# A GLA and convolution trunk on eight cores: attention order moved across tile borders, weight loads in pieces, final scaling split over ScalarE and Pool

## The chip, the cores and the metric

One Trainium2 chip, all eight cores, each with one program and its own data: one prompt sequence of 2048 tokens and 16 of the 128 sample tokens. The cores exchange nothing. The metric is the device time of the slowest core in microseconds (us).

## The reference

A residual trunk of two layers, d_model 1024, and a final RMSNorm:

```
layer 0:  h = rmsnorm(x);  q, k, v, g, a_low, hb, gate_b, gate_c, z = h @ w_in
          log_a = logsigmoid(a_low @ w_gate_up + b) / 16
          S_t = diag(a_t) S_(t-1) + k_t^T v_t;   o_t = q_t S_t        (4 heads, 128 x 256 states)
          o = rmsnorm(o) * silu(g);   y = gate_b * dwconv3(gate_c * hb) * silu(z)
          x = x + concat(o, y) @ w_out
layer 1:  h = rmsnorm(x);  a, a_gate, z = h @ w_in + b_in;  u = a * sigmoid(a_gate)
          y = silu(layernorm(dwconv31(u))) * silu(z);   x = x + y @ w_out + b_out
out:      rmsnorm(x) * final_norm_g, and the new states
```

The prompt starts from zero states. Each sample token starts from its own state of 4 x 128 x 256 numbers, which is read, updated and written back.

## The kernel before

Every engine has its own instruction list, written out by hand in program order: `pe_*` for TensorE, `dve_*` for VectorE, `act_*` for ScalarE, `pool_*` for GpSimd (Pool), `sp_*` for the DMA queue of SyncE. Waits on semaphores tie the lists together, and an instruction that waits holds everything behind it on its engine. Eight PSUM banks are handed out in a fixed order (`r5`, `r8`, `rz`): a matmul group waits until the last reader of its bank is done (`is_free`), a reader waits for `is_full`.

There are three stages.

- **P1** (to about 265 us): RMSNorm of x, transposes, and the short-convolution half of layer 0.
- **P2** (to about 669 us): 16 tiles of 128 tokens through the attention half. In tile t, TensorE does `pe_low(t+1)` (the low-rank gate code, L717), `pe_sc(t)` (scores, L773), `pe_h1(t-2)` (transposes for layer 1, L856), `pe_la(t+1)` (L727), the sample state products (`pe_state`, L880 and L891, tiles 0 to 7), `pe_o(t)` (L787, L789), and then projections for tile t+1 among which stands `pe_b(t+1)` (the running sum of log_a, L733 and L736). The tile ends with `pe_omT(t)` (L812) and the two output halves, `pe_out_y` (L823) and `pe_out_o` (L831). VectorE answers with `dve_low` (bias and copy of the code into the one buffer aaug, L1522), `dve_sc` (masked scores, L1540), `dve_om` (L1564) and `dve_out` (residual add, L1586). ScalarE has, at the head of the tile, `act_x1(t-1)` (squares, Ln and Exp for the RMSNorm of the tile before, L1245 to L1249), then `act_front1(t+1)` (Exp and Ln that make la, L1166 and L1169), `act_v(t+1, 0)`, `act_front2(t+1)`, `act_onorm(t)` (L1202 to L1209), the casts of sample states for the second `pe_state` (`act_cast`, L1236), `act_S` and `act_g` (Silu). Exp and Ln share one table of ScalarE; Silu needs another, so each tile has two table loads.
- **C** (to the end): layer 1 and the final norm. For each of eight channel blocks c, `pe_cproj` (L983) makes u, which goes to DRAM (ud, L474) and comes back in another layout (X, eight DMAs at L479) for the convolution matmuls `pe_conv` (L998). Pool builds the tap matrices (L640, 64 of them, g = 0 to 63) and issues the loads of the weights Wz and Woc. SyncE also loads the rows of x back (xo[q], L491) and writes the convolution's result (yd, L499). Then come `pe_z` (L1030), the LayerNorm (`dve_ln`, `act_sl`, and Pool's product ycT, L669), `pe_cout` (L1054), the residual `dve_add` (L1799), and per group of 128 rows q = 0 to 15 the final norm: `act_sq` and `act_fin` (L1341 to L1348) make rstd2, `dve_fin` (L1805) does the scaling and the weight product in one instruction, `sp_out` writes.

Pool loads the two weights in bursts:

```python
            if g == 31:
                ...
                for c in range(8):
                    pool.dma_start(out=Wz[:, c], in_=D["w_z"][c]).then_inc(S("wz_in"), 16)
            if g == 47:
                ...
                pool.dma_start(out=Woc, in_=D["w_oc"]).then_inc(S("woc_in"), 16)
```

Of the kernel before, what the change touches and what calls it, by code (L numbers as in the profile page):

```python
# [56 lines left out]
def build_nc():  # L57
# [218 lines left out]
    for key in (("a", 16), ("la", 16), ("a", 0), ("la", 0), ("q", 16), ("k", 16), ("b", 0), ("bl", 0), ("q", 0), ("k", 0),  # L276
                ("v", 16), ("pt", 16), ("pt2", 16), ("tqk", 0), ("v0", 0), ("v1", 0), ("us", 0), ("us", 1), ("up", 0)):
        r5(key)
    for t in range(16):
# [183 lines left out]
    def sp_C():  # L463
# [7 lines left out]
        for c in range(9):  # L471
            if c < 8:
# [159 lines left out]

    def pool_C():
# [1394 lines left out]
```

## Time and profile before

| what | value |
|---|---|
| time, median of 3 runs | 979.86 us (979.64 to 981.11) |
| the profiled execution: time, span of its slowest core | 981.23 us, 980.1 us |
| spans of cores 0 to 7 | 980.1, 964.1, 963.5, 970.5, 972.6, 965.1, 966.8, 975.3 us |
| busy on core 0: PE, DVE, ACT, POOL | 886.8, 534.1, 459.5, 231.7 us |
| PE waits of core 0 in P2 and C | see the rows below |

The profiled execution's time lies 1.13 us over the span of its slowest core, and 1.37 us over the median of the three runs. All rows are of core 0, the slowest, where they do not name another. An idle time in brackets is counted from the modelled end of the instruction before; matmuls overlap, so that the engine could in truth have issued somewhat earlier than that end.

### The profile page before, as it was taken

What the parts mean: (1) busy time and instruction counts of PE and PEld (TensorE: products, weight loads), DVE (VectorE), ACT (ScalarE), POOL (GpSimd) and SP (SyncE); (2) the same over time, 40 slices, a digit from 0 to 9 for tenths busy, and PEclk for the clock granted to TensorE, in tenths of its full rate; (3) what the DMA queues carried; (4) which work ended last, traced back from release to release, by engine and by line L of the source; (5) the groups of instructions that cost most, each with busy time, mean ns of one, the idle gap of its engine ahead of it and who ended that gap; (6) DMA issues with size and microseconds to landing.
All of it is one profiled execution on the core that took longest, in us unless ns stands there. A gap on an engine that the chain in (4) does not pass through costs nothing.

```text
span 980.1 us, 17802 instructions; the slowest of 8 cores (963.5 to 980.1 us)
## 1 busy us (share of the span) xinstructions
PE 886.8 (90%) x5635; PEld 479.4 (49%) x5695; DVE 534.1 (54%) x980; ACT 459.5 (47%) x941; POOL 231.7 (24%) x230
## 2 busy tenths in 40 slices
PE   1899999999789899999999999989999969998995
PEld 1555555555444444444444444445555636554542
DVE  3677656565536455555544444444344533447887
ACT  4554222222246456556555555542333413665673
POOL 2000100000111222222101111223545736725440
PEclk9999999999989999999999999999999989999998
DMA  8991399500044433333301111195365884554385
GB/s 232 237 178 27 41 174 169 91 1 1 26 107 137 140 130 130 130 129 130 108 22 44 43 45 44 44 181 153 110 214 141 204 203 159 154 136 141 88 309 218
DMA packets 64727, 121.73 MB, mean 124 GB/s; under 512 B 6767, under 2 KB 41087, under 8 KB 63453
## 3 DMA queue, kind: packets, MB, share of 16 engines
q1 hardware_dynamic: 51357, 75.76, 24.3%
q0 software_dynamic: 13280, 44.83, 22.6%
q8 instruction: 49, 0.80, 0.3%
q14 instruction: 41, 0.34, 0.1%
HBM read 109.42 MB, written 40.57 MB: 153 GB/s over the span
## 4 chain that ended last, share of the span: by engine, by line
PE 67%; ACT 11%; DMA 8%; issue 6%; DVE 5%; SPq 2%; POOL 1%; ACTq 0%; DVEq 0%; POOLq 0%; another core or an unknown queue 0%
PE ps L696 19%; PE ps L755 12%; PE ps L983 8%; PE ps L1030 5%; PE ps L823 5%; PE ps L831 5%; PE ps L1054 4%; DMA glas<-sb_s0r 2%; PE ps L998 2%; DMA sb_cc<-ud 2%; DMA sb_rr<-x 2%; DMA ud<-sb_cc 2%; ACT sb_rr L1134 1%; ACT L1247 1%; ACT sb_xn L1245 1%
## 5 line engine op out<-in xcount | busy, mean ns | idle before, releaser
L696 PE MATMUL ps<-sb_hT,sb_Wsc 128*128 128x416 bf16 (+1 forms) x1280 | 226.2, 340 | 1.2 <-DVE sb_hT L1454 1.2
L755 PE MATMUL ps<-sb_rr,sb_hT 128*128 128x512 bf16 x747 | 174.5, 385 | 1.3 <-issue 0.3
L696 PEld LDWEIGHTS ps<-sb_hT,sb_Wsc 128*128 128x128 bf16 x1280 | 125.7, 98 | 100.4 <-issue 4.1
L755 PEld LDWEIGHTS ps<-sb_rr,sb_hT 128*128 128x128 bf16 x768 | 75.1, 99 | 86.5 <-issue 7.4
L983 PE MATMUL ps<-sb_hT,sb_rr 128*128 128x416 bf16 (+1 forms) x640 | 113.0, 338 | 0.7 <-DVE sb_cc L1722 0.7
L640 POOL TENSOR_TENSOR sb_cc<-sb_cc 128x640 bf16<-128x640 f32 x64 | 79.3, 1275 | 67.7 <-PE ps L998 67.6
L983 PEld LDWEIGHTS ps<-sb_hT,sb_rr 128*128 128x128 bf16 x640 | 62.0, 98 | 49.4 <-issue 0.8
L569 POOL DMA_DIRECT2D sb_s0r<-sgla x32 | 22.6, 708 | 236.1 <-DVE sb_yT L1493 140.8
L1245 ACT ACTIVATE sb_xn<-sb_xt 128x1024 bf16<-128x1024 f32 x16 | 16.9, 1056 | 118.8 <-PE ps L856 100.7
L1722 DVE SCALAR_TENSOR_TENSOR sb_cc<-ps,sb_smalls,sb_cc 128x416 bf16<-128x416 f32 (+1 forms) x40 | 37.8, 948 | 51.6 <-ACT sb_cc L1367 51.5
L823 PE MATMUL ps<-sb_Wob,sb_yT 128*128 128x512 bf16 x252 | 61.9, 387 | 0.2
L1367 ACT ACTIVATE sb_cc<-ps,sb_smalls 128x416 f32<-128x416 f32 (+1 forms) x40 | 24.2, 604 | 78.5 <-PE ps L983 78.5
L831 PE MATMUL ps<-sb_rr,sb_omTf 128*128 128x512 bf16 x245 | 57.3, 380 | 0.6
L1586 DVE TENSOR_TENSOR sb_xt<-ps,sb_xt 128x512 f32<-128x512 f32 x32 | 22.1, 692 | 62.5 <-PE ps L831 62.5
L1030 PE MATMUL ps<-sb_hT,sb_rr 128*128 128x512 bf16 x249 | 55.5, 379 | 0.6 <-issue 0.3
L1148 ACT ACTIVATE sb_szb<-ps 128x416 f32<-128x416 f32 (+1 forms) x40 | 20.6, 514 | 74.5 <-PE ps L696 74.5
L1479 DVE SCALAR_TENSOR_TENSOR sb_tb<-sb_ub,sb_smalls,sb_tb 128x416 f32<-128x416 f32 (+1 forms) x40 | 25.8, 645 | 48.9 <-ACT sb_tb L1150 48.9
L998 PE MATMUL ps<-sb_cc 128*128 128x256 bf16 x320 | 42.3, 283 | 8.6 <-DMA sb_cc<-ud 8.6
L626 POOL TENSOR_TENSOR sb_xt<-sb_xt,sb_s0r 128x512 f32<-128x512 f32 x14 | 17.5, 1265 | 135.4 <-DVE sb_xn L1595 135.4
L1146 ACT COPY sb_rr<-ps 128x416 f32<-128x416 f32 (+1 forms) x40 | 20.0, 500 | 60.4 <-PE ps L696 57.4
L1054 PE MATMUL ps<-sb_rr,sb_cc 128*128 128x512 bf16 x187 | 43.0, 390 | 3.4 <-POOL sb_cc L669 2.7
L1556 DVE SCALAR_TENSOR_TENSOR sb_Ut<-sb_Ut,sb_dec,ps 128x256 f32<-128x256 f32 x60 | 26.0, 477 | 31.9 <-PE ps L798 31.7
(258 smaller groups left out, 1371.6 us busy)
## 6 DMA issues: line engine op xcount, KB each, us to landing
sb_rr<-x SPq DMA_DIRECT2D x16, 512.0 KB, 17.6
sb_xt<-x SPq DMA_DIRECT2D x16, 512.0 KB, 3.7
sb_s0r<-sgla POOLq DMA_DIRECT2D x32, 256.0 KB, 3.0
glas<-sb_s0r POOLq DMA_DIRECT2D x32, 256.0 KB, 3.0
x1d<-sb_xt SPq DMA_DIRECT2D x16, 512.0 KB, 2.6
yd<-sb_cc SPq DMA_DIRECT2D x64, 128.0 KB, 4.1
sb_cc<-yd SPq DMA_DIRECT2D x32, 256.0 KB, 4.2
sb_Wsc<-w_sc POOLq DMA_DIRECT2D x7, 1024.0 KB, 30.5
```

Of the source, the lines that this page charges most:

```text
L640: pool.tensor_tensor(out=Wcv[g % 8].rearrange("k m (p c) -> k (m p) c", p=8), in0=eye16.rearrange("k (o c) -> k o c", o=1).broadcast_to([1 ...
L696: mm = pe.matmul(bk(key)[:, :n], Wsc[c % 5][:, g, kc, :], hT[:, kc, 416 * b:416 * b + n], start=(kc == 0), stop=(kc == 7))
L755: mm = pe.matmul(bk((nm, t))[:nt(t), :], hT[:, kc, col0(t):col0(t) + nt(t)], WG[nm][:, kc, :], start=(kc == 0), stop=(kc == 7))
L823: pe.matmul(bk(key)[:], yT[:, c, col0(t):col0(t) + 128], Wob[:, c, n * 512:(n + 1) * 512], start=(c == 0), stop=False)
L831: mm = pe.matmul(bk(key)[:], omTf[:, kc * 128:(kc + 1) * 128], Wot[:, kc, n * 512:(n + 1) * 512], start=False, stop=(kc == 7))
L983: mm = pe.matmul(bk(key)[:, :n], Wab[c][:, kc, g, :], hT[:, kc, 416 * b:416 * b + n], start=(kc == 0), stop=(kc == 7))
L998: mm = pe.matmul(bk(key)[:, 256 * i:256 * (i + 1)], Wcv[g % 8][:, m, :], X[c % 2][:, g % 8, 4 - m:260 - m], start=(m == 0), stop=(m == 4))
L1030: mm = pe.matmul(bk(key)[:], Wz[:, c, kc, :], hT[:, kc, 1024 * h + 512 * j:1024 * h + 512 * (j + 1)], start=(kc == 0), stop=(kc == 7))
L1054: mm = pe.matmul(bk(key)[:], ycT[b][:, c, 128 * p:128 * (p + 1)], Woc[:, c, n * 512:(n + 1) * 512], start=(c == 0), stop=(c == 7))
L1245: act.activation(out=xn1[:], in_=xt[t % 2][:], func=AF.Square, accum_out=ssq1[:, t:t + 1]).then_inc(S("act_ssq1"), 1)
L1556: ins = dve.scalar_tensor_tensor(out=Ut[:, h, :], in0=Ut[:, h, :], scalar=dec[(t - 1) % 3][:, h:h + 1], in1=pd, op0=ALU.mult, op1=ALU.add)
L1722: dve.scalar_tensor_tensor(out=uc[c % 2][:, :, 52 * b:52 * b + np_ // 8], in0=pa[:, :np_].rearrange("k (n p) -> k p n", p=8), scalar=bias, ...
```

## The change

- **P2 order.** `low(t+2)` and `sc(t+1)` move from the head of the next tile to the end of tile t, between the two output halves, on TensorE and VectorE alike; `low(1)` and `sc(0)` go ahead of the loop. The bank order stays what it was. On ScalarE `act_front1(t+1)` moves ahead of `act_x1(t-1)`, and the two casts of tiles 0 to 7 ahead of `act_onorm`.
- **Loads in C.** Wz's eight loads are issued one behind each tap matrix g = 16 to 23, where they were a burst behind g = 31. Woc's one load becomes eight, behind g = 27, 31, ..., 55. The loads of xo[q] are moved: q = 1 alone at c = 4, then two each at c = 5, 6 and 7 (before: two each at c = 4, 5 and 6 and one at c = 7).
- **Final norm of q = 0 to 11.** `dve_fin(q)` is dropped; ScalarE scales in place by rstd2 (`act_xo`), and Pool multiplies by the weight (`pool_fin`). q = 0 to 3 stand among the LayerNorm's third block, q = 4 to 11 behind Pool's last ycT product and, on ScalarE, between the squares. q = 12 to 15 stay with VectorE.
- **Samples' root.** The two instructions that make the samples' rstd2 move from behind `act_fin` of q = 11 to behind that of q = 9.

```diff
@@ pe_P2 (dve_P2 has the same move) @@
+        pe_low(1)
+        pe_sc(0)
         for t in range(16):
             nx = t < 15
-            if nx:
-                pe_low(t + 1)
-            pe_sc(t)
...
             pe_out_o(t, 0)
+            if t < 14:
+                pe_low(t + 2)
+            if nx:
+                pe_sc(t + 1)
             pe_out_o(t, 1)
@@ act_P2 @@
             nx = t < 15
+            if nx:
+                act_front1(t + 1)
             if t > 0:
                 act_x1(t - 1)
...
             if nx:
-                act_front1(t + 1)
                 act_v(t + 1, 0)
                 act_front2(t + 1)
+            if t < 8:
+                act_cast(4 * t + 2)
+                act_cast(4 * t + 3)
             act_onorm(t)
             if t == 9:
                 act_onorm_s()
-            if t < 8:
-                act_cast(4 * t + 2)
-                act_cast(4 * t + 3)
@@ sp_C, pool_C @@
-                for q in range(max(0, 2 * c - 7), min(8, 2 * c - 5)):
+                for q in ((0,), (1,), (2, 3), (4, 5), (6, 7))[c - 3] if c >= 3 else ():
...
-            if g == 31:
+            if g == 15:
                 pool.wait_ge(*is_full(("g0", 15)))
                 pool.wait_ge(*is_full(("g1", 15)))
-                for c in range(8):
-                    pool.dma_start(out=Wz[:, c], in_=D["w_z"][c]).then_inc(S("wz_in"), 16)
-            if g == 47:
                 for n in range(2):
                     pool.wait_ge(*is_full(("out%d" % n, 15)))
-                pool.dma_start(out=Woc, in_=D["w_oc"]).then_inc(S("woc_in"), 16)
+            if 16 <= g < 24:
+                pool.dma_start(out=Wz[:, g - 16], in_=D["w_z"][g - 16]).then_inc(S("wz_in"), 16)
+            if 24 <= g < 56 and g % 4 == 3:
+                pool.dma_start(out=Woc[:, g // 4 - 6], in_=D["w_oc"][:, g // 4 - 6]).then_inc(S("woc_in"), 16)
...
                 pool.tensor_tensor(out=ycT[b][:, c, :], ...).then_inc(S("pool_ycT"), 1)
+                if b == 2 and c % 2:
+                    pool_fin(c // 2)
+        for q in range(4, 12):
+            pool_fin(q)
@@ new @@
+    def pool_fin(q):
+        if q == 0:
+            pool.wait_ge(S("fg_in"), 16)
+        pool.wait_ge(S("act_xo"), q + 1)
+        pool.tensor_tensor(out=xo[q], in0=xo[q], in1=fgbc, op=ALU.mult).then_inc(S("pool_fin"), 1)
+    def act_xo(q):
+        act.wait_ge(S("act_r2"), 1 if q < 4 else 2 if q < 8 else q - 5)
+        act.activation(out=xo[q], in_=xo[q], func=AF.Copy, scale=rstd2[:, q:q + 1]).then_inc(S("act_xo"), 1)
@@ sp_out @@
-        sp.wait_ge(S("dve_fin"), q + 1)
+        if b < 3:
+            sp.wait_ge(S("pool_fin"), q + 1)
+        else:
+            sp.wait_ge(S("dve_fin"), q - 11)
@@ act_C @@
             act_sl(2, 2 * i + 1)
+            act_xo(i)
...
         for i in range(4):
+            if i < 2:
+                act_xo(4 + 2 * i)
+                act_xo(5 + 2 * i)
             act_sq(8 + i)
             act_fin(2 + i, 8 + i, 9 + i)
+            if i == 1:
+                (the samples' Ln and Exp, moved up from behind the loop)
+            if i > 1:
+                act_xo(4 + 2 * i)
+                act_xo(5 + 2 * i)
@@ dve_C @@
-        for i in range(4):
-            dve_fin(i)
-            dve_ln(2, 2 * i)
-            dve_ln(2, 2 * i + 1)
+        for i in range(8):
+            dve_ln(2, i)
...
             dve_add(2, i)
-            if i % 2:
-                dve_fin(4 + i // 2)
...
-            if i % 2:
-                dve_fin(8 + i // 2)
-        for i in range(3):
-            dve_fin(12 + i)
+            if i in (4, 6):
+                dve_fin(10 + i // 2)
+        dve_fin(14)
```

## Rows read from the trace of the kernel before

**Rows 1.** Cores: span, mean granted TensorE clock.

```profile
core 0: 980.1 us, clock 0.977
...
core 7: 975.3 us, clock 0.982
```

**Rows 2.** Waits of PE, core 0: us in total, times, longest.

```profile
PE ps L998 <- DMA sb_cc<-ud: 8.6, 1, 8.6
PE ps L891 <- ACT sb_snr L1236: 8.0, 8, 3.2
PE ps L727 <- DVE sb_aaug L1522: 6.1, 12, 1.1
PE ps L733 <- ACT sb_la L1169: 4.3, 7, 1.0
```

**Rows 3.** PE's timeline, tile 10: start, us, instructions [idle before <-releaser].

```profile
531.99 0.61 PE L856 MATMUL ps<-sb_identb,sb_xn 128*128 128x128 bf16 x8
...
537.32 0.38 PE L733 MATMUL ps<-sb_la,sb_trib 128*128 128x512 bf16 x1 [0.50 <-ACT sb_la L1169]
...
537.85 8.79 PE L755 MATMUL ps<-sb_rr,sb_hT 128*128 128x512 bf16 x39
...
554.84 0.61 PE L856 MATMUL ps<-sb_identb,sb_xn 128*128 128x128 bf16 x8
```

**Rows 4.** ScalarE's timeline, head of tile 10.

```profile
533.92 1.28 ACT L1247 ACT_TABLE_LOAD   x1
...
535.71 0.58 ACT L1166 ACTIVATE ps<-ps 128x512 f32<-128x512 f32 x1
536.38 0.69 ACT L1169 ACTIVATE sb_la<-ps,sb_one_t 128x512 bf16<-128x512 f32 x1
```

**Rows 5.** VectorE's timeline, tile 10: the gated outputs.

```profile
544.90 1.74 DVE L1564 SCALAR_TENSOR_TENSOR sb_om<-ps,sb_rso,sb_sghr 128x256 bf16<-128x256 f32 x4 [0.84 <-ACT sb_sghr L1225]
```

**Rows 6.** PE's timeline, heads of tiles 3 and 4, which have sample states.

```profile
363.61 0.61 PE L856 MATMUL ps<-sb_identb,sb_xn 128*128 128x128 bf16 x8
...
387.90 0.61 PE L856 MATMUL ps<-sb_identb,sb_xn 128*128 128x128 bf16 x8
```

**Rows 7.** L998 by source, cores 0 and 2: ns min/median/max, first and last start.

```profile
L998 PE MATMUL ps<-sb_cc x320: 269/273/421, 697.7 to 855.2; 128*128 128x256 bf16 x160
...
L998 PE MATMUL ps<-sb_cc x320: 269/273/284, 690.9 to 838.5; 128*128 128x256 bf16 x160
```

**Rows 8.** Pool's and SP's timelines, stage C, and L474's landing times.

```profile
748.68 4.31 POOL L647 DMA_DIRECT2D sb_rr<-w_z  x8
...
788.78 0.60 POOL L651 DMA_DIRECT2D sb_rr<-w_oc  x1
...
791.16 13.57 SPq L499 DMA_DIRECT2D yd<-sb_cc  x8
...
DMA to landing us min/median/max: 2.6/2.6/10.9
```

**Rows 9.** VectorE's, ScalarE's, Pool's and SP's timelines, the end.

```profile
911.06 2.24 DVE L1805 SCALAR_TENSOR_TENSOR sb_rr<-sb_rr,sb_rstd 128x1024 f32<-128x1024 f32 x1
...
970.60 3.67 DVE L1805 SCALAR_TENSOR_TENSOR sb_rr<-sb_rr,sb_rstd 128x1024 f32<-128x1024 f32 x3
974.19 1.41 DVE L1886 SCALAR_TENSOR_TENSOR sb_rr<-sb_rr,sb_rstd 128x512 f32<-128x512 f32 x2
...
948.99 1.06 ACT L1341 ACTIVATE sb_cc<-sb_hT 128x1024 bf16<-128x1024 f32 x1
...
950.62 0.20 ACT L1348 ACTIVATE sb_rstd<-sb_rstd 128x1 f32<-128x1 f32 x1
...
946.26 1.27 POOL L669 TENSOR_TENSOR sb_hT<-sb_cc 128x512 bf16<-128x512 f32 x1 [0.78 <-DVE sb_hT L1799]
...
971.18 2.11 SPq L525 DMA_DIRECT2D ys<-sb_xos  x4
```

**Rows 10.** Pool's groups by form: busy us, mean ns.

```profile
L631 POOL TENSOR_TENSOR sb_rr<-sb_rr 128x1024 f32<-128x1024 f32 x8 | 19.1, 2406 | 0.0
```

More of the change, by code:

```diff
@@ L276, in build_nc @@
     for key in (("a", 16), ("la", 16), ("a", 0), ("la", 0), ("q", 16), ("k", 16), ("b", 0), ("bl", 0), ("q", 0), ("k", 0),
-                ("v", 16), ("pt", 16), ("pt2", 16), ("tqk", 0), ("v0", 0), ("v1", 0), ("us", 0), ("us", 1), ("up", 0)):
+                ("v", 16), ("pt", 16), ("pt2", 16), ("tqk", 0), ("v0", 0), ("v1", 0), ("us", 0), ("us", 1), ("up", 0), ("a", 1), ("sc", 0)):
         r5(key)
@@ L325, in build_nc @@
         r5(("out1", t))
+        if t < 14:
+            r5(("a", t + 2))
+        if nx:
+            r5(("sc", t + 1))
     for st in range(9):
@@ L526, in sp_C @@
         for n in range(2):
-            sp.wait_ge(S("dve_fin"), 16 + n)
+            sp.wait_ge(S("dve_fin"), 4 + n)
             sp.dma_start(out=rows(D["y"], 3, 3)[:, 512 * n:512 * (n + 1)], in_=xo[15][:, 512 * n:512 * (n + 1)]).then_inc(S("out_last"), 16)
@@ L968, in pe_P2 @@
             pe_out_o(t, 0)
+            if t < 14:
+                pe_low(t + 2)
+            if nx:
+                pe_sc(t + 1)
             pe_out_o(t, 1)
@@ L1059, in pe_cout_b @@
         if b == 0:
-            pe.wait_ge(S("woc_in"), 16)
+            pe.wait_ge(S("woc_in"), 16 * 8)
         for p in range(4):
@@ L1285, in act_P2 @@
             nx = t < 15
+            if nx:
+                act_front1(t + 1)
             if t > 0:
@@ L1421, in act_C @@
         for i in range(4):
+            if i < 2:
+                act_xo(4 + 2 * i)
+                act_xo(5 + 2 * i)
             act_sq(8 + i)
             act_fin(2 + i, 8 + i, 9 + i)
-        act.wait_ge(*is_full(("xq", 1)))
-        act.activation(out=rstd2[:, 16:17], in_=bk(("xq", 1))[:, 0:1], func=AF.Ln, scale=1.0 / 1024, bias=eps_r[:, 0:1]).then_inc(*reads_out(("xq", 1)))
-        act.wait_ge(*is_read(("xq", 1)))
-        act.activation(out=rstd2[:, 16:17], in_=rstd2[:, 16:17], func=AF.Exp, scale=-0.5).then_inc(S("act_r2s"), 1)
+            if i == 1:
+                act.wait_ge(*is_full(("xq", 1)))
+                act.activation(out=rstd2[:, 16:17], in_=bk(("xq", 1))[:, 0:1], func=AF.Ln, scale=1.0 / 1024, bias=eps_r[:, 0:1]).then_inc(*reads_out(("xq", 1)))
+                act.wait_ge(*is_read(("xq", 1)))
+                act.activation(out=rstd2[:, 16:17], in_=rstd2[:, 16:17], func=AF.Exp, scale=-0.5).then_inc(S("act_r2s"), 1)
+            if i > 1:
+                act_xo(4 + 2 * i)
+                act_xo(5 + 2 * i)
         for i in range(3):
@@ L1657, in dve_P2 @@
         dve_tqk(0)
+        dve_low(1)
+        dve_sc(0)
         for t in range(16):
             nx = t < 15
-            if nx:
-                dve_low(t + 1)
-            dve_sc(t)
             if t >= 2:
@@ L1704, in dve_P2 @@
             dve_out(t, 0)
+            if t < 14:
+                dve_low(t + 2)
+            if nx:
+                dve_sc(t + 1)
             dve_out(t, 1)
@@ L1801, in dve_fin @@
     def dve_fin(q):
-        if q == 0:
+        if q == 12:
             dve.wait_ge(S("fg_in"), 16)
-        dve.wait_ge(S("act_r2"), 1 if q < 4 else 2 if q < 8 else q - 5)
+        dve.wait_ge(S("act_r2"), q - 5)
         dve.scalar_tensor_tensor(out=xo[q], in0=xo[q], scalar=rstd2[:, q:q + 1], in1=fgbc, op0=ALU.mult, op1=ALU.mult).then_inc(S("dve_fin"), 1)
```

3 lines of the change are left out of this document (removed).

## Prediction, made before the changed kernel ran

> **What bounds the kernel now.** First the cores: core 0 sets the time with 980.1 us, 4.8 more than core 7 [rows 1]. Then the waits of TensorE, since the page shows it busy for 886.8 of 980.1 us: only what shortens its list or its waits can move the time, up to the tail. Of its waits those that the change touches are one of 8.6 us for X in stage C, and in P2 those at L891, L727 and L733, 18.4 us together [rows 2]; that view has smaller ones at L736 and L787 which have the same causes. Then one P2 tile on TensorE, ScalarE and VectorE, to see what the waits hang on; then stage C's DMA issues; last the tail, where TensorE has ended and VectorE's last instructions set the end [rows 9].
>
> **P2, tiles 8 to 14.** A tile without sample states runs from one L856 to the next in 22.85 us [rows 3]. Its own matmuls are ten groups of eight with 512 columns, which issue at (8.79 - 0.38) / 39 = 0.216 us each [rows 3], 17.3 us, and some 8,200 further columns, at the same pace 3.5 us, with 0.1 for the four one-column ones: 20.9 us. So about 1.9 us is waiting. It has one cause: `low` and `sc` are issued behind the last output group, and VectorE copies them only behind its last residual add; la comes late, and ScalarE makes la (L1166, L1169) only behind `act_x1` with its table load. With the move VectorE does both copies while `pe_out_o(t, 1)` runs (8 x 0.216 = 1.7 us for two short copies; that is the cover), and `pe_la` issues right behind L856.
>
> A new chain takes the place: `act_front1` now comes first after Silu, so the table load stands in it. Count from L856, H: the transposes take 0.44, la 0.38 (done at H+0.8), ScalarE loads from H+0.9, Exp H+2.2, Ln H+2.9 (1.3 us from load to the next function and 0.67 from Exp to Ln [rows 4]). From Ln's start to L733 it was 537.32 - 536.38 = 0.94 us [rows 3, 4], so b can issue at H+3.8. TensorE's own work ahead of b is 0.44 + 0.23 + 0.87 + 0.22 + 1.73 = 3.5. A wait of 0.3 is left. Behind it ScalarE does x1 (1.75 us without its load), v, eb, enb and is at `act_onorm` at H+6.7, against H+6.9 before (mostly no gain), so om is out of VectorE at about H+14.6, as now (544.90 + 1.74 - 531.99 = 14.65 [rows 3, 5]). TensorE now reaches `omT`, which needs om, at H+16.7; without the waits and with low and sc gone from the head it reaches it at H+15.1. The cover of ScalarE's chain shrinks from 2 us to about 0.5. Everything queued behind x1 on ScalarE (v, eb, enb, onorm) has its reader later than this. Gain per tile 1.9 - 0.3 - 0.1 = 1.5 us, seven tiles: 10.5. Tiles 12 and 13, where x1 of the samples stands ahead of la too, waited longest at L733 (1.0 [rows 2]): 0.8 more.
>
> **P2, tiles 0 to 7.** From L856 to L856 it is 24.29 us [rows 6]; the tile's own work is the 20.9 plus two state steps, by the gaps between starts in the same timeline 22.6. `pe_state`'s second half waits on the casts (L891, 8 times, 8.0 [rows 2]), as four squares, Ln and Exp stand before them; with the casts first they end near H+7.9, and L891 is due at H+8.6. la is covered here, as one state step stands ahead of b. Gain 1.7 us, tiles 2 to 7: 10.2. Tile 0 gives the 0.8 of its cast. Tile 1 gives nothing on core 0: its 3.2 us [rows 2] is a sample state that the DMA brings late, and the cast now makes ScalarE wait for it with onorm behind it. I take 1.5 us off for new short waits on banks (the first state product needs the bank of `out1`, which VectorE frees about when TensorE comes). Tile 15 is bound by ScalarE's chain to om, nothing. P2 in all: 10.5 + 0.8 + 10.2 + 0.8 - 1.5 = 20.8 us. Bounds: 12 (half the waits come back) and 26 (all of them go, tile 1 too).
>
> Here a page speaks against the change. The trace shows 1.3 us from load to function and nothing more [rows 4]. The Trainium skill (ScalarE: Activation LUTs, What ACT_TABLE_LOAD costs) has each switch cost a drain on top, some 2.7 us in all. By that rule la would be 1.4 us later and om, behind two loads, 2.8 us later, and P2 would gain about nothing: 969 us of span by the sum below. The last rival gives the mechanism a price.
>
> **Stage C's loads.** Pool issues 8 loads of Wz within 4.31 us at 748.68 and all of Woc at 788.78 [rows 8]. Behind the first burst one ud write lands after 10.9 us instead of 2.6, and behind the second SyncE needs 13.57 us to issue eight yd writes [rows 8]; so X of block 5 comes 8.6 us late [rows 2] and TensorE restarts cold. The whole loss: from the first L998 to the last it is 157.5 us on core 0 and 147.6 on core 2, which has no such wait, so 9.9 us [rows 7]. In pieces, Woc is two parts per block of 20 us, a quarter of the burst. Wz's eight parts now spread over some 14 us of block 2 (each 1.24 us of tap matrix and 0.54 of issue), and that block has no xo load. Its ud write may take 5 instead of 2.6 us; X then lands near 12 us into the block and is due at 20. So the stall goes: 9.9 us. Bounds: 0 (it turns up elsewhere) and 9.9. Pool's issue time itself is nothing: it waits for the convolutions with several us per block to spare. The xo rows move one block later and are used no sooner than a block after.
>
> **The final norm.** For q = 0 to 3 TensorE is at z, 12 groups of 1.73 us; ScalarE has 4 x 1.06 more by the Square of the same width [rows 9], inside its idle time, and Pool 4 x 2.4 more [rows 10]: 8 x 1.3 + 9.6 = 20 of some 21 us until sl of the fourth block begins. Both are hidden by z and the second cout block, and cover gone would cost a few us. VectorE is freed of 1.28 to 2.24 us each [rows 9].
>
> The tail. Pool ends its last ycT at 947.5; then eight products of 2.4 us [rows 10], the first when ScalarE has scaled q = 4 at 950.1: 950.2 + 19.2 = 969.4, or 971 where VectorE's last scalings collide with it (2.24 instead of 1.28 [rows 9]). ScalarE from 949.0: eight scalings of 1.0, seven squares with Ln and Exp of 1.74 (948.99 to 950.62 and the start of the next [rows 9]), 0.45 for the samples: 969.5, and 2.6 more for q = 15 split in halves with its Identity: 972.1, or 973 with VectorE's waits for q = 12 and 13. Before, that was 971.0. VectorE then has only q = 14 (done by then) and the two halves: to 974.5, where before three scalings and the halves ran from 970.60 to 975.6 [rows 9]. SyncE still has the samples' four writes in front (2.11 us [rows 9]) and ends its issues 1 to 1.5 us sooner. I take 1.2 us gained; bounds: 3 lost (Pool and VectorE slow each other on every product) and 2 gained. The samples' root comes sooner, where its matmul is already done; nothing waits for it, 0.
>
> By the Trainium skill (SBUF — State Buffer, two separate sides) a VectorE instruction with two SBUF inputs and a Pool instruction shut each other out for their whole length; the 2.24 us agree. At the tail that would put two or three products behind one another, some 2 us, inside the bounds above.
>
> **The sum.** 980.1 - 20.8 - 9.9 - 1.2 = 948.2 us of span for core 0, with the 1.13 around it 949.3 us, and less the 1.37 by which the profiled execution lay over the median: 948 us. Core 7 with P2's and the tail's gain alone comes to 975.3 - 20.8 - 1.2 = 953.3 [rows 1], so it sets the time only if X stays late there.
>
> **Rivals.** (1) The forecast, 943 to 953: chance 0.62. (2) A load still delays X on some core, in block 2 or 3 for Wz or later for Woc. For it: block 2 is nearly filled with transfers; against: 8 us of margin. Price up to 9.9, time 953 to 959: 0.13. (3) ScalarE becomes the bound of P2: its cover at om is only 0.5 us, and any 0.8 us more on its chain takes back half the gain: 956 to 962. For it: the arithmetic above; against: its old place at H+6.9 is kept. 0.13. (4) More than forecast: the late sample state of tile 1 clears as well (3.2 us and a cold restart), and no bank waits: 938 to 943: 0.07. (5) The change does not do what it says, P2's waits come back whole and X's too: 978 to 980: 0.01. (6) Slower: the table load holds ScalarE longer than the 1.3 us shown, twice per tile. Against the cover of 0.5 and the 1.5 gained it must add 2 us per tile to eat P2's gain, and 0.75 more (11.1 / 15) to eat stage C's too; from 2.8 us per tile on the kernel is slower. At 4 us per tile it would be 980 + 15 x 1.2 = 998; 2.8 gives 978 to 982. For it: the load is now on the path of la, where it was not; against: the same load took 1.3 us before. 0.04. The page on ScalarE named above would put the kernel at this break-even point.
>
> **How the numbers follow.** The time is that of case 1. The range holds cases 1 and 4 and most of 2 and 3: 939 to 961. About 0.2% (2 us) is what a measurement of this kernel tells from none. Faster: cases 1 to 4 and a part of 5 and 6, 0.96; same 0.02; slower 0.02.
>
> **What would show it.** L727 and L787 gone from TensorE's waits, L733 at 0.3 us in tiles 8 to 14 and absent before; L891 only in tile 1; L856 to L856 near 21.3 and 22.6 us; a table load ahead of L1166 and none at `act_x1`; no L998 wait for X; ud landing within 5 us; VectorE's last half at 1 to 2 us sooner against TensorE's last matmul. A wait of TensorE at omT on VectorE's om in every tile would show case 3. The forecast is wrong if X is late in block 2, or if omT waits.

## The result, and the profile of the changed kernel

The changed kernel took 975.03 us (median) beside 979.99 us for the kernel before, measured in turn on one chip: ratio 0.9947, 95% interval 0.9934 to 0.9961. It gained 5 us where 32 were forecast; 975 lies outside the range of 939 to 961. Some executions, of either kernel, fall into a slower state in which the cores of one die show a lower granted clock; all ratios leave these out.

The cores' spans, which answer to [rows 1]:

```profile
core 0: 972.1 us, clock 0.976
...
core 3: 976.1 us, clock 0.975
...
core 5: 962.0 us, clock 0.983
...
core 7: 963.4 us, clock 0.981
```

Core 0 fell by 8.0 us, core 7 by 11.9; core 3 now sets the time. TensorE's waits on core 0 answer to [rows 2] (in total, times, longest):

```profile
PE ps L1001 <- DVE sb_cc L1757: 5.8, 3, 2.6
PE ps L827 <- DVE sb_om L1596: 5.4, 1, 5.4
PE ps L770 <- ACT sb_sghr L1243: 5.2, 8, 1.0
PE ps L1016 <- DMA sb_cc<-ud: 5.0, 1, 5.0
PE ps L906 <- ACT sb_snr L1254: 4.0, 2, 3.4
...
PE ps L895 <- DVE sb_xt L1618: 3.1, 7, 0.7
```

L1016, L906, L742 and L748 are the old L998, L891, L727 and L733. The last two have left the top of the list, L906 remains in two tiles only, and the wait for X is 5.0 instead of 8.6. Three groups are new: L770 (the projections) for the Silu, L895 (part of a slab product, as the sample state products of `pe_state` are called here) for the residual add, and L1001 (the convolution's projection) for VectorE's L1757. The tiles of P2 show where the first two stand. This is tile 4 on TensorE, from head to head; it answers to [rows 6]:

```profile
387.75 0.61 PE L871 MATMUL ps<-sb_identb,sb_xn 128*128 128x128 bf16 x8
...
388.96 0.39 PE L895 MATMUL ps<-sb_vS,sb_kms 32*128 32x256 bf16 x4 [0.39 <-DVE sb_xt L1618]
...
397.00 0.40 PE L906 MATMUL ps<-sb_snr,sb_qaM 128*32 128x256 bf16 x4
...
401.54 1.89 PE L770 MATMUL ps<-sb_rr,sb_hT 128*128 128x512 bf16 x8 [0.58 <-ACT sb_sghr L1243]
...
411.62 0.61 PE L871 MATMUL ps<-sb_identb,sb_xn 128*128 128x128 bf16 x8
```

From head to head it is 23.87 us where [rows 6] has 24.29. The casts no longer hold L906. The eight matmuls at 401.54 are `v1` of the next tile. These banks are handed out five in turn (`r5`), so `v1` gets the one taken five uses earlier; with the uses `pd`, `pd`, `k` and `g1` between, that is g0's, and only the Silu at the end of ScalarE's chain frees it. Tile 10, without slabs, answers to [rows 3], on TensorE and then on ScalarE:

```profile
527.00 0.61 PE L871 MATMUL ps<-sb_identb,sb_xn 128*128 128x128 bf16 x8
...
531.62 0.38 PE L748 MATMUL ps<-sb_la,sb_trib 128*128 128x512 bf16 x1
...
549.14 0.61 PE L871 MATMUL ps<-sb_identb,sb_xn 128*128 128x128 bf16 x8
```

```profile
527.90 1.28 ACT L1184 ACT_TABLE_LOAD   x1 [8.40 <-PE ps L742]
529.20 0.58 ACT L1184 ACTIVATE ps<-ps 128x512 f32<-128x512 f32 x1
...
533.95 0.41 ACT L1220 ACTIVATE sb_om<-ps 128x256 bf16<-128x256 f32 x1
```

With H for the tile's first L871, the new chain runs nearly as laid out: load at H+0.9, the norm at H+6.95, b at H+4.6 without a wait. In tile 8, which has no step for the samples ahead of b, b issues at H+3.8 as forecast (487.05 less 483.24). From load to Exp it is 1.30 us, as in [rows 4].

In stage C, block 4 (VectorE, Pool, TensorE, core 0):

```profile
764.99 4.64 DVE L1782 TENSOR_TENSOR sb_cc<-sb_cc 128x480 f32<-128x480 f32 x1
...
770.30 0.95 DVE L1757 SCALAR_TENSOR_TENSOR sb_cc<-ps,sb_smalls,sb_cc 128x416 bf16<-128x416 f32 x1
```

```profile
761.22 4.96 POOL L651 TENSOR_TENSOR sb_cc<-sb_cc 128x640 bf16<-128x640 f32 x4
766.13 0.59 POOL L662 DMA_DIRECT2D sb_rr<-w_oc  x1
766.74 2.35 POOL L635 TENSOR_TENSOR sb_rr<-sb_rr 128x1024 f32<-128x1024 f32 x1
```

```profile
771.39 7.09 PE L1001 MATMUL ps<-sb_hT,sb_rr 128*128 128x416 bf16 x32 [2.59 <-DVE sb_cc L1757]
```

L1782 is the samples' tap product, a VectorE product of two SBUF operands. In the kernel before it takes at most 1.29 us on core 0; here, in blocks 4 and 5, 4.64. It ends 0.54 us after Pool's row sum. L1757, queued behind it, empties TensorE's next bank late, and TensorE waits 2.59 us and restarts slowly (32 matmuls in 7.09 us, where the pace of 8.61 us for 48 nearby gives 5.7). The same again at 795.43. The kernel before had the same neighbours, but VectorE got in ahead of the row sum (Pool, then VectorE):

```profile
759.08 9.89 POOL L640 TENSOR_TENSOR sb_cc<-sb_cc 128x640 bf16<-128x640 f32 x8 [6.09 <-PE ps L998]
768.93 2.77 POOL L631 TENSOR_TENSOR sb_rr<-sb_rr 128x1024 f32<-128x1024 f32 x1
```

```profile
768.38 1.11 DVE L1747 TENSOR_TENSOR sb_cc<-sb_cc 128x480 f32<-128x480 f32 x1
```

X is now late in block 2, where Wz's pieces are issued (TensorE, then the landing of the ud writes, core 0; compare [rows 8]):

```profile
732.83 2.29 PE L1016 MATMUL ps<-sb_cc 128*128 128x256 bf16 x10 [4.98 <-DMA sb_cc<-ud]
```

```profile
DMA to landing us min/median/max: 2.6/2.7/7.1
```

The end of the program, VectorE and Pool, beside [rows 9]:

```profile
958.60 1.73 DVE L1840 SCALAR_TENSOR_TENSOR sb_rr<-sb_rr,sb_rstd 128x1024 f32<-128x1024 f32 x1 [1.56 <-ACT sb_rstd L1372]
...
961.45 2.17 DVE L1840 SCALAR_TENSOR_TENSOR sb_rr<-sb_rr,sb_rstd 128x1024 f32<-128x1024 f32 x1
963.54 0.68 DVE L1834 TENSOR_TENSOR sb_rr<-ps,sb_rr 128x512 f32<-128x512 f32 x1
...
965.82 1.41 DVE L1916 SCALAR_TENSOR_TENSOR sb_rr<-sb_rr,sb_rstd 128x512 f32<-128x512 f32 x2 [0.41 <-ACT sb_rstd L1472]
```

```profile
952.07 10.47 POOL L642 TENSOR_TENSOR sb_hT<-sb_hT,sb_rr 128x1024 f32<-128x1024 f32 x4 [0.55 <-ACT sb_hT L1365]
```

TensorE's last product ends at 959.99, VectorE at 967.23: 7.2 us behind it, where before it was 975.60 less 968.69, 6.9. VectorE's scaling of q = 13 meets a Pool product, takes 2.17 instead of 1.27, and stands ahead of the last add (L1834), which starts 3.55 us behind the end of TensorE's last product, where before it was 0.1 (968.80 less 968.69).

By stretches of the program, on all cores (us; P2 is from TensorE's last projection of P1 to its first of the convolution, stage C from there to the first z matmul, tail from the start of the last output product to the end of the span):

| kernel | P2 | stage C | z to last product | tail |
|---|---|---|---|---|
| before, core 0 | 405.9 | 165.8 | 134.0 | 11.8 |
| before, other cores | 399.7 to 403.6 | 155.1 to 162.9 | 133.2 to 134.2 | 11.8 to 11.9 |
| changed, core 0 | 396.0 | 168.2 | 132.6 | 12.5 |
| changed, other cores | 391.5 to 396.4 | 161.7 to 169.7 | 133.4 to 133.7 | 12.3 to 12.4 |

P2 gained 9.9 us on core 0 and 3.9 to 10.1 elsewhere; the mean of the eight cores went from 401.9 to 394.6 us, 7.3 less. The shortest stage C of any core went from 155.1 to 161.7 us.

### The profile page after: what moved, and what is told of

Its sections match the earlier page's. It is cut to its first block, busy times and chain, and to the rows that moved or that the text cites. A ratio compares the mean times of both kernels' runs of the same rounds, so it can differ in the third digit from the quotient of the medians.

```text
span 976.1 us, 17894 instructions; the slowest of 8 cores (962.0 to 976.1 us)
## 1 busy us (share of the span) xinstructions
PE 895.3 (92%) x5695; PEld 479.6 (49%) x5695; DVE 525.3 (54%) x968; ACT 468.5 (48%) x953; POOL 262.7 (27%) x249
## 4 chain that ended last, share of the span: by engine, by line
PE 69%; ACT 12%; DMA 6%; DVE 5%; issue 5%; SPq 1%; POOL 1%; ACTq 0%; DVEq 0%; POOLq 0%
PE ps L711 19%; PE ps L770 10%; PE ps L1001 9%; PE ps L1048 6%; PE ps L846 5%; PE ps L1072 5%; PE ps L838 5%; PE ps L1016 3%; DMA glas<-sb_s0r 2%; DMA sb_rr<-x 2%; ACT sb_rr L1152 1%; DMA sb_cc<-ud 1%; ACT sb_om L1220 1%; ACT sb_xn L1263 1%; DVE sb_cc L1782 1%
## 5 line engine op out<-in xcount | busy, mean ns | idle before, releaser
L770 PE MATMUL ps<-sb_rr,sb_hT 128*128 128x512 bf16 x768 | 178.3, 386 | 4.9 <-ACT sb_sghr L1243 4.9
L1001 PE MATMUL ps<-sb_hT,sb_rr 128*128 128x416 bf16 (+1 forms) x640 | 116.7, 344 | 5.9 <-DVE sb_cc L1757 5.9
L770 PEld LDWEIGHTS ps<-sb_rr,sb_hT 128*128 128x128 bf16 x768 | 74.5, 99 | 93.5 <-issue 16.4
L1001 PEld LDWEIGHTS ps<-sb_hT,sb_rr 128*128 128x128 bf16 x640 | 62.9, 99 | 57.5 <-issue 10.7
L573 POOL DMA_DIRECT2D sb_s0r<-sgla x32 | 22.6, 708 | 240.7 <-DVE sb_yT L1525 140.8
L1757 DVE SCALAR_TENSOR_TENSOR sb_cc<-ps,sb_smalls,sb_cc 128x416 bf16<-128x416 f32 (+1 forms) x40 | 37.8, 946 | 54.4 <-ACT sb_cc L1391 54.4
L846 PE MATMUL ps<-sb_rr,sb_omTf 128*128 128x512 bf16 x256 | 61.2, 383 | 0.0
L1016 PE MATMUL ps<-sb_cc 128*128 128x256 bf16 x320 | 42.5, 284 | 4.0 <-DMA sb_cc<-ud 4.0
L1596 DVE SCALAR_TENSOR_TENSOR sb_om<-ps,sb_rso,sb_sghr 128x256 bf16<-128x256 f32 x64 | 26.8, 478 | 28.1 <-ACT sb_sghr L1243 28.1
```

What stands on the lines that cost most here:

```text
L770: mm = pe.matmul(bk((nm, t))[:nt(t), :], hT[:, kc, col0(t):col0(t) + nt(t)], WG[nm][:, kc, :], start=(kc == 0), stop=(kc == 7))
L846: mm = pe.matmul(bk(key)[:], omTf[:, kc * 128:(kc + 1) * 128], Wot[:, kc, n * 512:(n + 1) * 512], start=False, stop=(kc == 7))
L1001: mm = pe.matmul(bk(key)[:, :n], Wab[c][:, kc, g, :], hT[:, kc, 416 * b:416 * b + n], start=(kc == 0), stop=(kc == 7))
L1016: mm = pe.matmul(bk(key)[:, 256 * i:256 * (i + 1)], Wcv[g % 8][:, m, :], X[c % 2][:, g % 8, 4 - m:260 - m], start=(m == 0), stop=(m == 4))
L1596: ins = dve.scalar_tensor_tensor(out=om[:, h * 256:(h + 1) * 256], in0=bk(("o%d" % n, t))[:, hh * 256:(hh + 1) * 256], scalar=rso[:, h:h + 1],
L1757: dve.scalar_tensor_tensor(out=uc[c % 2][:, :, 52 * b:52 * b + np_ // 8], in0=pa[:, :np_].rearrange("k (n p) -> k p n", p=8), scalar=bias, ...
```

## The experiments

Twelve kernels ran, each in turn with the kernel before; ratios are to the kernel before on the same chip.

**Three parts of the change, each alone.** The first holds the reordering of P2 on all engines (lists of `low`, `sc`, `act_front1`, casts):

```
-            if nx:
-                pe_low(t + 1)
-            pe_sc(t)
...
             pe_out_o(t, 0)
+            if t < 14:
+                pe_low(t + 2)
+            if nx:
+                pe_sc(t + 1)
```

> Only the P2 order of the change (low and sc moved, front1 ahead of x1, casts ahead of onorm) on the kernel before. Theory A, read from the two traces: P2 gave 9.5 of the forecast 20.8 us, because in tiles 2 to 7 ScalarE's chain (load, Exp, Ln, x1, casts, onorm, S, load, Silu) now frees the bank of g0 too late for v1, so those tiles go 24.3 to 23.9 us instead of 22.6; so this kernel is 9 to 10 us faster than before in the span of each core, and its stage C is that of before with its X wait near block 5. Rival: P2's gain is taken back in stage C whatever stands there, as the cores then meet in the same DMA traffic; then it is 0 to 5 us faster.

The second holds the loads in pieces and the xo rows:

```
-            if g == 31:
...
+            if 16 <= g < 24:
+                pool.dma_start(out=Wz[:, g - 16], in_=D["w_z"][g - 16]).then_inc(S("wz_in"), 16)
+            if 24 <= g < 56 and g % 4 == 3:
+                pool.dma_start(out=Woc[:, g // 4 - 6], in_=D["w_oc"][:, g // 4 - 6]).then_inc(S("woc_in"), 16)
```

> Only the loads of the change (Wz behind g 16 to 23, Woc in eight, xo rows later) on the kernel before. Theory B: the loads cost time: X of block 2 comes 2 to 5 us late on most cores and VectorE's product of the sample taps (4.6 us instead of 1.1) holds TensorE twice for 2.6 us, against the X wait of block 5 that goes; the stretch from the first L983 to the first L1030 is 160 to 168 us on every core, where before it was 156.5 on most and 165.8 on core 0. Time 0 to 4 us slower than before. Rival (the forecast): 6 to 10 us faster.

The third holds the final scaling by ScalarE and Pool and the samples' root:

```
+            act_xo(i)
...
+        for q in range(4, 12):
+            pool_fin(q)
```

> Only the final norm of the change (ScalarE and Pool do q 0 to 11, root sooner) on the kernel before. From the traces: last matmul to end 12.5 us where it was 11.8, and the stretch from first L1030 to last matmul 1.4 us shorter, so 0.5 to 1 us faster, which the times can't tell from none. Rival: Pool's eight products at the end slow VectorE and SyncE more where TensorE is not ahead, 1 to 3 us slower.

Measured: P2 alone 971.54, ratio 0.9892 [0.9871, 0.9914]; loads alone 983.38, 1.0029 [1.0014, 1.0045]; final norm alone 980.32, 0.9996 [0.9981, 1.0011]. The medians add up to the whole: 8.6 gained, 3.3 lost and 0.2 lost are 5.1, and the change gained 5.0. That they meet so closely is in part luck, as each has an interval of 1.5 to 2 us to either side. P2 alone came just under the 9 to 10 us of its Theory A, and the loads came out within the 0 to 4 us slower of Theory B. So the loads in pieces, counted at 9.9 us gained, cost 3.3, and P2 gave less than half of its 20.8. With the final norm the tail grows from 11.8 or 11.9 us to 12.3 to 12.5, and the stretch ahead of it shrinks by 0.4 us (mean of the cores, 133.9 to 133.6).

**Where the pieces of Woc stand.** The changed kernel, with

```
-            if 24 <= g < 56 and g % 4 == 3:
+            if 24 <= g < 56 and g % 4 == 1:
```

> The changed kernel with Woc's eight issues behind g = 25, 29, ..., 53 in place of 27, 31, ..., 55, so that none stands right ahead of Pool's row product. Theory C: VectorE's product of the sample taps took 4.64 us because it was shut out by Pool's tap matrix, then by the DMA issue, then by the row product behind it (2.35 us) without a gap; with the issue elsewhere it is let in after one tap matrix, 1.1 to 1.9 us, and TensorE's two waits of 2.6 us at cproj go: 5 to 6 us faster than the changed kernel. Rival: the wait comes from the DMA traffic or from Pool's row product itself, and the product stays over 3 us; same time.

Measured: 975.01, ratio 0.9933 [0.9916, 0.995]; no change. The tap product stays at 4.6 us although no issue stands between the tap matrices and the row sum any more (VectorE and Pool, core 3):

```profile
757.18 4.62 DVE L1782 TENSOR_TENSOR sb_cc<-sb_cc 128x480 f32<-128x480 f32 x1
```

```profile
755.86 0.59 POOL L662 DMA_DIRECT2D sb_rr<-w_oc  x1
756.47 2.51 POOL L651 TENSOR_TENSOR sb_cc<-sb_cc 128x640 bf16<-128x640 f32 x2
758.93 2.34 POOL L635 TENSOR_TENSOR sb_rr<-sb_rr 128x1024 f32<-128x1024 f32 x1
```

So the last issue ahead of the row sum is not the cause, and Theory C fell. VectorE came 0.7 us into a pair of tap matrices and was let in neither between the two nor ahead of the row sum.

**The casts back.** The changed kernel, with

```
-            if t < 8:
-                act_cast(4 * t + 2)
-                act_cast(4 * t + 3)
             act_onorm(t)
             if t == 9:
                 act_onorm_s()
+            if t < 8:
+                act_cast(4 * t + 2)
+                act_cast(4 * t + 3)
```

> The changed kernel with its two casts of ScalarE put back behind the norm of the output. Theory A (what holds a tile with state slabs at 23.88 us is the PSUM bank of g0, which v1 of the next tile takes, and which ScalarE frees with the Silu at the end of its chain): the casts still stand ahead of the Silu, so the Silu comes no sooner, the wait of L770 for L1243 (5.2 us on core 0 over 8 tiles) stays, the square sums come 1.0 us sooner, and the tiles 2 to 7 stay within 0.3 us of 23.88; the kernel within 2 us of the changed one. Theory B (the casts ahead of the norm are the fault, and delay om and the second half of the output): the tiles 2 to 7 fall by about 0.7 us each, the kernel is 4 to 5 us faster than the changed one.

Measured: 0.9959 [0.9935, 0.9984], not distinguishable from the changed kernel. The tiles 3 to 7 last 24.09 us; the wait for the cast is back, 8.8 us over 8 tiles, and the one for the Silu is gone, as TensorE comes to `v1` later. Theory A had the size within its 0.3 us but expected the Silu's wait to stay: a miss. Theory B fell: moving the casts forward gained 0.22 us a tile. It removed a wait of 1.0 us a tile (8.8 less the longest, 1.8, over 7) and exposed the Silu's of 0.65 (5.2 over 8).

**g0 behind k.** The changed kernel, with, for t < 8,

```
             if nx:
                 pe_proj(t + 1, "k")
+            if t < 8:
+                pe_proj(t, "g0")
             pe_proj(t, "g1")
```

and g0's earlier place taken out for these tiles.

> The changed kernel with the g0 projection of tiles 0 to 7 put behind the second slab product and behind k, directly ahead of g1, with its PSUM bank taken in that place; nothing else. v1 then takes the bank of a slab product, not g0's. Theory A (bank of g0): the wait of L770 for the Silu (0.69 us in each of tiles 2 to 7 on core 0) goes, and the tile period falls from 23.88 to 23.2, P2 by 4 to 5 us, the kernel from 975 to about 970.5. Theory B (ScalarE's chain as a whole is the bound of these tiles, the bank only the place where it shows): the wait turns up again at omT or at the output (L827, L895), the period stays at 23.7 to 23.9, and the kernel within 1 us of 975.

Measured: 0.9939 [0.9911, 0.9967]. The tiles last 23.57 us (half of what A expected), the Silu's wait is gone, and the cast's is back at 0.5 us in each tile, since the second slab product now comes a g0 sooner (TensorE, tile 4):

```profile
392.59 0.40 PE L909 MATMUL ps<-sb_snr,sb_qaM 128*32 128x256 bf16 x4 [0.52 <-ACT sb_snr L1260]
```

Nothing can be read from the kernel's time: six tiles of 0.3 us are less than its interval, and X was 5.0 to 5.6 us late on cores 0, 1 and 5, as on single cores of the changed kernel.

**The second slab product and g0 behind k.** The same with `pe_state(4 * t + 2)` moved too, so that the order is q, k, slab product, g0, g1, v1:

```
             if nx:
                 pe_proj(t + 1, "k")
+            if t < 8:
+                pe_state(4 * t + 2)
+                pe_proj(t, "g0")
             pe_proj(t, "g1")
```

> The changed kernel with, in tiles 0 to 7, the second slab product and g0 both put behind k (order q, k, slab product, g0, g1, v1), their PSUM banks taken in that order. The run with g0 alone behind k had tiles 2 to 7 at 23.57 us: the wait for the Silu was gone, and 0.5 us of wait for the cast of the slab came up at L906's counterpart. Theory A (the projections stand too early against ScalarE's chain, only their order is wrong): with the slab product 1.9 us later no wait for the cast or the Silu is left, the tiles 2 to 7 last 23.0 to 23.2 us, P2 is 4 us shorter than the changed kernel's. Theory B (ScalarE's and VectorE's chain bounds these tiles at about 23.5): the wait turns up again, at omT, the output or g0, and the tiles stay at 23.5 or more. The kernel's time beside the changed one: 2 to 4 us faster under A, 0 to 2 under B; late X loads on single cores can hide either.

Measured: 966.0, ratio 0.9863 [0.9835, 0.9891]. Tile 4 on TensorE, from its head to the next:

```profile
382.61 0.61 PE L873 MATMUL ps<-sb_identb,sb_xn 128*128 128x128 bf16 x8
...
391.72 0.40 PE L908 MATMUL ps<-sb_snr,sb_qaM 128*32 128x256 bf16 x4
392.05 5.35 PE L772 MATMUL ps<-sb_rr,sb_hT 128*128 128x512 bf16 x24
...
405.60 0.61 PE L873 MATMUL ps<-sb_identb,sb_xn 128*128 128x128 bf16 x8
```

22.99 us, without a wait but the 0.39 at the tile's head. Theory A holds and gave more than it said: P2 on core 0 is 386.5 us, 9.5 less than in the changed kernel. Of that, tiles 2 to 7 are 5.35 (143.5 less 138.15); 4.1 stand ahead of tile 2, where the wait for tile 1's late slab shrank. That stretch was 70.4 to 76.9 us on core 0 over the kernels with the reordered P2, so one core does not prove this second share. Over all eight cores P2's mean fell from 394.6 us to 387.1, 7.5 less, and it is some 386 in the last two kernels below, which have the same order, while the five other kernels with the changed kernel's order lie at 393.1 to 394.3. So some 2 us besides the tiles are gained.

**The row sums behind the last tap matrix.** The changed kernel, with

```
-            if 39 <= g < 63 and g % 8 == 7:
-                pool_row(g // 8 - 4)
-        for q in range(3, 8):
+        for q in range(8):
             pool_row(q)
```

> The changed kernel with Pool's first three row sums (after tap matrices 39, 47 and 55) put behind the last tap matrix, with the other five. Theory A (VectorE is shut out of the tap product L1782 until Pool's run of tap matrix and row sum ends): with no row sum at the end of the run, L1782 falls from 4.6 us to 2.5 or less in blocks 4 and 5, the two waits of TensorE at L1001 for L1757 (2.6 us each, each with a slow start after it) go, and the kernel is 5 to 7 us faster than the changed one where no late X load hides it: 968 to 971. Theory B (the long product comes from the pieces of Woc issued by Pool, or from the tap matrices alone): L1782 stays over 4 us, the two waits stay, and the kernel stays at 974 to 976.

Measured: 966.6, ratio 0.9853 [0.9816, 0.9889]. The tap product takes at most 1.95 us and both waits of 2.6 are gone, so Theory A holds; the gain is more than the 5 to 7 us that it named. It ran while Pool issued a DMA (Pool, then VectorE, core 3):

```profile
755.99 4.97 POOL L651 TENSOR_TENSOR sb_cc<-sb_cc 128x640 bf16<-128x640 f32 x4
760.91 0.59 POOL L662 DMA_DIRECT2D sb_rr<-w_oc  x1
```

```profile
759.74 1.74 DVE L1780 TENSOR_TENSOR sb_cc<-sb_cc 128x480 f32<-128x480 f32 x1
```

759.74 + 1.74 = 761.48, of which 0.65 is its own length where nothing else runs. Stage C is 154.7 to 154.9 us on cores 1, 2 and 5, which have no late X, against 169.5, 163.2 and 163.0 in the changed kernel.

**Pieces spread wider, with P2 alone.** On the kernel with P2's orders alone:

```
+            if 16 <= g < 48 and g % 4 == 0:
+                pool.dma_start(out=Wz[:, g // 4 - 4], in_=D["w_z"][g // 4 - 4]).then_inc(S("wz_in"), 16)
+            if 48 <= g and g % 2 == 0:
+                pool.dma_start(out=Woc[:, g // 2 - 24], in_=D["w_oc"][:, g // 2 - 24]).then_inc(S("woc_in"), 16)
```

> The attention orders alone (971.5 in the earlier run), with Wz in eight pieces, one after every fourth tap matrix from 16 to 44, and Woc in eight pieces, one after every second from 48 on; x rows and row sums where they were in the kernel before. Theory A (the late X load, 9 to 10 us on cores 3, 4 and 6 in the attention orders alone, comes from the eight Wz issues in one burst, whose 2 MB land beside it): with one or two pieces beside each X load no wait for ud is over 3 us on any core, the stretch from the first convolution projection to the first z projection is 155 to 159 us on every core against 155 to 167, and the kernel is 963 to 966. Theory B (X is late from the traffic of the neighbour cores or from its own issue time, whatever Wz does): waits for ud of 5 us or more stay on some cores, and the kernel stays at 969 to 973. Theory C (pieces between the tap matrices lengthen the product L1782 as in the changed kernel): TensorE waits at L1001's counterpart for VectorE, 2.6 us and more, and the time is over 968.

Measured: 0.9962 [0.9937, 0.9986], slower than P2's orders alone. No core waits for ud now, so Theory A's mechanism is right: with the burst of Wz that wait was 8.2 to 9.7 us on cores 2, 3, 4 and 6 (P2 alone). But Theory C holds too: the waits of 2.6 us are back with stage C at 161 to 163 us, and a new one of 6.5 us stands behind z, for a product of 128 x 128 (VectorE, then Pool, core 3):

```profile
823.27 15.95 DVE L1765 TENSOR_TENSOR sb_cc<-sb_cc 128x128 f32<-128x128 f32 x1 [0.17 <-DVE sb_cc L1762]
```

```profile
825.67 0.59 POOL L652 DMA_DIRECT2D sb_rr<-w_oc  x1
826.29 1.28 POOL L641 TENSOR_TENSOR sb_cc<-sb_cc 128x640 bf16<-128x640 f32 x1
827.52 11.54 POOL L632 TENSOR_TENSOR sb_rr<-sb_rr 128x1024 f32<-128x1024 f32 x5
```

With P2's orders alone the same product takes 1.11 us amid the same kind of tap matrices, with no issue ahead of them. Here it ends 0.16 us after the fifth row sum. A transfer under way does not explain that: the pieces of Woc (L652) landed on this core within 10.2 us of their issue, the last, issued at 825.67, thus by 835.9, and the product ended at 839.22.

**Issues only at the ends of Pool's runs.** The changed kernel, with the issues behind the row sum:

```
+            if 39 <= g < 63 and g % 8 == 7:
+                pool_row(g // 8 - 4)
+            if 15 <= g < 47 and g % 8 == 7:
+                for c in range(2):
+                    pool.dma_start(out=Wz[:, g // 4 - 3 + c], in_=D["w_z"][g // 4 - 3 + c]).then_inc(S("wz_in"), 16)
+            if 47 <= g and g % 8 == 7:
+                for c in range((0, 3, 6)[g // 8 - 5], (3, 6, 8)[g // 8 - 5]):
+                    pool.dma_start(out=Woc[:, c], in_=D["w_oc"][:, c]).then_inc(S("woc_in"), 16)
```

> The changed kernel with Pool's issues of Wz and Woc only at the ends of its runs of eight tap matrices, behind the row sum: two pieces of Wz at 15, 23, 31 and 39, three, three and two of Woc at 47, 55 and 63. Row sums stay where the change has them. Theory A (VectorE is let in between two instructions of Pool only while no DMA issue of Pool has gone before in the same run; a row sum behind such a run is what made 4.6 us of it): the tap product takes 0.8 to 1.4 us in every block, the two waits of TensorE for L1757 (2.6 us) go, and with two pieces beside each X load the waits for ud stay under 3 us: first convolution projection to first z projection 155 to 159 us on all cores, the kernel at 960 to 964. Theory B (the row sum directly behind the tap matrices is what shuts VectorE out, issues or not): L1782 stays at 4.6 us in blocks 4 and 5, the kernel at 970 to 974.

Measured: 961.62, ratio 0.981 [0.9785, 0.9835]. Pool and VectorE, block 4 of core 3:

```profile
752.01 9.89 POOL L651 TENSOR_TENSOR sb_cc<-sb_cc 128x640 bf16<-128x640 f32 x8 [9.25 <-PE ps L1018]
761.87 2.77 POOL L635 TENSOR_TENSOR sb_rr<-sb_rr 128x1024 f32<-128x1024 f32 x1
764.59 1.14 POOL L663 DMA_DIRECT2D sb_rr<-w_z  x2
```

```profile
761.32 1.11 DVE L1784 TENSOR_TENSOR sb_cc<-sb_cc 128x480 f32<-128x480 f32 x1
```

VectorE is let in between the eighth tap matrix and the row sum again, as before the change, and it is now the row sum that waits (2.77 us for 2.35). Stage C is 154.7 to 154.9 us on all eight cores. Theory A holds, B fell: the row sum behind the matrices does no harm where no issue has gone before it in the run.

**Both edits together, and the same without the final norm.** The edits of the last run and of the one with slab product and g0 behind k; then these on the kernel with P2's orders alone.

> Both edits together (slab product and g0 behind k; issues at the ends of the runs). If both theories A hold and the gains add, 4 us under the run with the issues at the ends alone: 956 to 960. If P2's gain is given back as a later or longer wait for X: the same as that run.

> As the kernel with both edits, with the final norm and the x rows as in the kernel before. The final norm alone measured 0.9996 of before, with 0.6 us more behind the last product and 0.5 us less ahead of it. Theory A (the final norm's edit is worth nothing): within 1 us of the kernel with both edits. Theory B (it pays once nothing else hides it, or costs its 0.6 us): a difference of 1 us or more.

Measured: 954.53, ratio 0.9744 [0.9717, 0.9771], and 954.74, ratio 0.9744 [0.9718, 0.9771]. The first is the fastest kernel of this study, 25 us below the kernel before; the gains add, and come to more than the 4 us expected (7.1 under the issues at the run ends alone; the expectation was 956 to 960). The final norm's edit is worth nothing here either.

## Why the prediction was wrong

**P2, tiles 8 to 14: right in mechanism, 8.3 of 11.3 us.** Tiles 8, 9 and 11 gained the 1.5 forecast, tile 12 1.7. Tiles 10, 13 and 14 gained 0.7, 0.5 and 0.9: they carry an extra step for the samples, which had lain inside the wait for la and now lies on TensorE's path. At L748, where 0.3 us of wait for la was forecast, four waits of 0.2 on average are left. The cover of ScalarE's chain at omT, put at 0.5 us, held: TensorE does not wait for om in these tiles, so rival 3 did not come about there. The table load on la's path took 1.28 us, the next function started 1.30 us after the load did, and the load started 0.08 us behind TensorE's matmul for it (527.90, against 527.44 + 0.38). The Trainium skill (ScalarE: Activation LUTs, What ACT_TABLE_LOAD costs) adds a drain of 1.38 us to each switch. The trace disagrees, with 1.30 us in all and 1.5 us gained a tile. The prediction drew two results from that rule, 969 and 978 to 982 us; by its own rival 6 (a cover of 0.5 us, then 1.5 us of gain, then a loss in every tile) only the second follows.

**P2, tiles 2 to 7: the step that failed, 0.44 us a tile instead of 1.7.** The working took away the wait for the cast and named one bank, out1's, as the new wait (it is there, 0.39 us). It did not ask which bank each later matmul of the shortened tile takes. `v1` takes g0's, which is free only after the last instruction of ScalarE's chain, and that chain had not become shorter. Moving g0 alone, then g0 with the slab product, took the two waits away in turn: 23.87, 23.57, 22.99 us. The forecast's 22.6 for the tile's own work was right (22.99 less the 0.39 on out1's bank), but that wait comes in every tile, 2.3 us over six, where 1.5 were taken off for all new waits. So 1.3 of the 1.7 were there to be had, but by an order that the change did not contain.

**P2, tiles 0, 1 and 15: 1.1 us lost on core 0, where 0.8 was gained in the forecast.** The stretch ahead of tile 2 went from 76.4 to 76.9 us, so tile 0's cast gave nothing that shows. Tile 15, put at nothing, went from 19.7 to 20.3 us: TensorE's wait for om there is 5.4 instead of 3.5. With 8.3 and 2.7 from the other tiles this is the 9.9 us of core 0.

**Stage C: the step with the wrong sign.** It was 9.9 us gained, and is 3.3 us lost with the loads alone. Three parts of it missed. First, "Pool's issue time itself is nothing": its time is, but issues inside a run of Pool instructions shut VectorE out of its tap product for 4.6 us, and that costs TensorE 2.6 us and a slow restart twice on every core. Stage C of the changed kernel is 161.7 us on core 7, which has no late X, against 154.7 without the collision, so 7.0 us. No rival named this, though the prediction used the same rule of shared ports at the tail; moving the row sums behind the last tap matrix, which removes it, gained 9 us on the changed kernel (0.9947 to 0.9853). Second, X is late in block 2, as rival 2 feared: Wz's eight pieces fall in one block, a ud write takes 7.1 us where 5 were allowed, and TensorE waits 5.0 us on core 0. With two pieces beside each X load no core waits. Third, the sum was made on core 0 alone, whose 8.6 us of X wait the other cores had not: theirs came to 0.5 to 5.4 us in that execution, while the new loss fell on all eight. Which cores wait changes with the execution (with the final norm alone it is 8.7 to 10.7 us on cores 0, 1, 2 and 6). The term itself was there to be had: with the issues at the run ends stage C is 154.7 to 154.9 us on every core, against 165.8 on core 0 and 159.1 on the mean of the cores before.

**The final norm: 0 instead of 1.2 us gained**, ratio 0.9996 [0.9981, 1.0011]. The stretch up to the last product is 0.4 us shorter, and the tail behind it 0.5 to 0.7 longer. The step that failed is VectorE at the end. The forecast had it free but for q = 14 and the two halves. In the changed kernel it first waits 1.56 us for the root of q = 12 from ScalarE, which now has the scalings in its list, then does q = 12 and 13 in 1.73 and 2.17 us beside Pool, and only then the last add. The mutual slowing that the bound of 3 us allowed for is seen: Pool's four products at the end take 10.47 us (2.6 each where 2.4 were counted). With the final norm alone VectorE's rows show the same 1.58, 1.72 and 2.16 us.

The tap product's 1.11 us with the issues at the run ends are a wait for the end of one tap matrix; the 4.62 and 15.95 us reach over the ends of several Pool instructions. By the Trainium skill (SBUF — State Buffer, SBUF: two separate sides) whichever of a VectorE instruction with two SBUF inputs and a Pool instruction that reads SBUF starts first holds the shared ports for its whole length. The 1.11 us agree with that; the 4.62 and 15.95 us show a longer hold than one instruction.

## What to carry over

When a wait is removed, ask for each later instruction of the shortened loop what frees its buffer, and place long independent work between the two; here the order q, k, slab, g0, g1, v1 was worth more than the change itself. Cutting a burst of transfers into pieces helps only if few pieces fall beside each urgent transfer, and the pieces issued by Pool belong behind its run of instructions, not inside it. Work out a gain on every core: a stall that only the slowest one has pays no more than its lead, and which cores have it can change from one execution to the next.

## What the hardware showed that was not expected

VectorE's products of two SBUF operands wait very differently for a busy Pool. Where Pool's run held no DMA issue, they were let in at the end of the tap matrix under way (at most 1.4 us in all, 0.65 alone). Where Pool had issued a DMA earlier in the same run, they were let in only at a later DMA issue (up to 2.7 us) or at the end of the run: 4.6 us, and 15.95 us for a product of 128 x 128. Not every later issue let them in: in the changed kernel the one at 766.13 did not. The runs show the condition and its price, in one direction and back; by what mechanism an issue has this effect on the instructions behind it they do not show, and nothing here tried it.
